# The first half down tile of each pair after the second of seven products, and the first whole down tile's parts ahead of the last gating

**Profile.** One profiled execution on the slowest core, in us unless ns is written; L12 is line 12 of the kernel. 1 busy time (PEld: TensorE's weight loads), 2 busy tenths in 40 slices (PEclk: granted clock), 3 DMA queues, 4 the chain that ended last, 5 costly groups with the idle time before them and its releaser, 6 DMA issues. The chain is left out here.

```text
span 2545.2 us, 39388 instructions
## 1 busy us (share of the span) xinstructions
PE 2404.7 (94%) x14866; PEld 2133.8 (84%) x14866; DVE 1876.8 (74%) x2797; ACT 1244.9 (49%) x2013; POOL 61.0 (2%) x91
## 2 busy tenths in 40 slices
PE   7998969999899999998999999999999988999998
PEld 4877847888799998886799997899988967999986
DVE  4887578999877775587767775677774796777754
ACT  5345437878635554246345553345552454445541
POOL 0011010000100000000000000000000000000000
PEclk8999989999999999999999999999999999999999
DMA  6774569999823333320322334223333312233232
GB/s 236 280 241 145 222 234 352 410 412 411 331 90 100 108 93 124 103 83 34 99 84 84 116 92 157 67 68 107 95 105 124 94 59 66 69 96 119 84 125 74
DMA packets 312569, 381.50 MB, mean 150 GB/s; under 512 B 16812, under 2 KB 229452, under 8 KB 312278
## 3 DMA queue, kind: packets, MB, share of 16 engines
q1 hardware_dynamic: 302904, 344.59, 39.9%
q0 software_dynamic: 6896, 26.22, 2.7%
q10 hardware_dynamic: 2606, 8.47, 0.8%
HBM read 345.65 MB, written 33.57 MB: 149 GB/s over the span
## 5 line engine op out<-in xcount | busy, mean ns | idle before, releaser
L1740 PE MATMUL PS<-xT_hi,w_part_hi 128*128 128x256 f32 (+1 forms) x1472 | 436.3, 296 | 10.2 <-DVE w_part_lo L1736 4.5
L1742 PE MATMUL PS<-xT_hi,w_part_lo 128*128 128x256 f32 (+1 forms) x1472 | 431.0, 293 | 0.0
L1741 PE MATMUL PS<-xT_lo,w_part_hi 128*128 128x256 f32 (+1 forms) x1472 | 431.0, 293 | 0.0
L2243 DVE TENSOR_TENSOR w_part_lo<-w_raw,w_part_hi 128x512 fp32r<-128x512 f32 x504 | 329.2, 688 | 88.9 <-ACT w_part_hi L2117 88.3
L2117 ACT ACTIVATE w_part_hi<-w_raw 128x512 fp32r<-128x512 f32 x504 | 293.6, 622 | 176.1 <-DVE w_raw L2246 135.6
L1740 PEld LDWEIGHTS PS<-xT_hi,w_part_hi 128*128 128x128 f32 x1472 | 282.2, 192 | 24.2 <-DVE w_part_lo L1736 6.1
L1741 PEld LDWEIGHTS PS<-xT_lo,w_part_hi 128*128 128x128 f32 x1472 | 282.6, 192 | 6.5 <-issue 0.2
L1742 PEld LDWEIGHTS PS<-xT_hi,w_part_lo 128*128 128x128 f32 x1472 | 282.4, 192 | 5.2
L1741 PE MATMUL PS<-x_sums,w_part_hi 128*128 128x256 f32 x864 | 244.5, 283 | 0.0
L1742 PE MATMUL PS<-x_sums,w_part_lo 128*128 128x256 f32 x864 | 244.4, 283 | 0.0
L1740 PE MATMUL PS<-x_sums,w_part_hi 128*128 128x256 f32 x864 | 244.3, 283 | 0.0
(11 more groups left out here) (549 smaller groups left out, 5360.1 us busy)
## 6 DMA issues: line engine op xcount, KB each, us to landing
expert_w_raw<-in_w SPq DMA_DIRECT2D x136, 512.0 KB, 7.5
w_raw<-in_ffn_w_gate SPq DMA_DIRECT2D x144, 256.0 KB, 3.1
w_raw<-in_ffn_w_up SPq DMA_DIRECT2D x144, 256.0 KB, 3.5
w_raw<-in_w SPq DMA_DIRECT2D x68, 512.0 KB, 7.7
w_raw<-in_w_in SPq DMA_DIRECT2D x56, 512.0 KB, 4.6
w_raw<-in_ffn_w_down SPq DMA_DIRECT2D x52, 512.0 KB, 4.4
head_rows<-in_ffn_w_down SPq DMA_DIRECT2D x36, 512.0 KB, 5.1
late_raw<-in_w_ada SPq DMA_DIRECT2D x32, 512.0 KB, 5.5
```

Source lines behind the costliest of these rows:

```text
L1740: nc.tensor.matmul(out, a[0][a_at], b[0][b_at], start=first, stop=False, skip_group_check=True)
L1741: nc.tensor.matmul(out, a[0][a_at], b[1][b_at], start=False, stop=False, skip_group_check=True)
L1742: return nc.tensor.matmul(out, a[1][a_at], b[0][b_at], start=False, stop=last, skip_group_check=True)
L2243: V.tensor_tensor(part_lo, part_source(i, step, g), part_hi.bitcast(f32), ALU.subtract).then_inc(z["lo"], 1)
```

**Starting point.**

| what | us |
| --- | --- |
| time, median of three runs | 2546.85 |
| the profiled execution's own time | 2547.06 |
| its span in the profile | 2545.2 |
| TensorE busy in the span | 2404.7 (94%) |
| VectorE busy | 1876.8 (74%) |
| ScalarE busy | 1244.9 (49%) |

**Computes.**

```python
SEQ, D_MODEL, D_FF, DEPTH_2 = 512, 1024, 2816, 2

def _swiglu(x, wg, wu, wd):
    return (jax.nn.silu(x @ wg) * (x @ wu)) @ wd

for l in range(DEPTH_2):
    h = 0.5 * _swiglu(x, ffn_w_gate[l, 0], ffn_w_up[l, 0], ffn_w_down[l, 0])
    x = _layernorm_2(ALPHA * x + h, ln_g[l, 0], ln_b[l, 0])
    ...
    h = 0.5 * _swiglu(x, ffn_w_gate[l, 1], ffn_w_up[l, 1], ffn_w_down[l, 1])
    x = _layernorm_2(ALPHA * x + h, ln_g[l, 2], ln_b[l, 2])
```

**Modification.** In each pair `DOWN_A` goes between P4 and P1 instead of after P1, in the numbers of the ring and in the programs of TensorE, ScalarE and VectorE. On ScalarE the third product's second upper part now follows the upper part of the gated rows of the pair before, and on VectorE its lower part follows the second sum of weights and the lower part of those rows. After the last pair, ScalarE and VectorE make the parts of the first whole down tile before the last gating instead of after it.

```diff
-            P2, P4, P1, DOWN_A, P5, P6, P3, P7, DOWN_B = 0, 2, 4, 6, 7, 9, 11, 13, 15
+            P2, P4, DOWN_A, P1, P5, P6, P3, P7, DOWN_B = 0, 2, 4, 5, 7, 9, 11, 13, 15
...
# ScalarE
                     for i in range(N_PAIRS + 1):
                         more = i < N_PAIRS
+                        if not more:
+                            split_hi(TD(N_PAIRS))
                         if i:
                             silu_of(i - 1, 0)
...
                         if more:
+                            hi(i, DOWN_A, 0)
                             hi(i, P1, 0)
-                            hi(i, P1, 1)
                         if i:
                             h_hi_of(i - 1, 1)
                         if more:
-                            hi(i, DOWN_A, 0)
+                            hi(i, P1, 1)
                             copied(i, P4, in_t2, 1, lower)
...
-                    for d in range(N_PAIRS, N_DOWN):
+                    for d in range(N_PAIRS + 1, N_DOWN):
                         split_hi(TD(d))
# VectorE
                     for i in range(N_PAIRS + 1):
                         more = i < N_PAIRS
+                        if not more:
+                            split_lo(TD(N_PAIRS))
                         if i:
                             add_2(i - 1)
...
                             summed(i, "a22", "a21", "a22", ALU.add)
+                            lo(i, DOWN_A, 0)
                             lo(i, P1, 0)
-                            lo(i, P1, 1)
                         if i:
                             gated(i - 1, 1)
...
                             summed(i, "a21", "a11", "a21", ALU.subtract)
-                            lo(i, DOWN_A, 0)
                         if i:
                             h_lo_of(i - 1, 1)
                         if more:
+                            lo(i, P1, 1)
                             lo(i, P5, 0)
...
-                    for d in range(N_PAIRS, FC // 2 + 3):
+                    for d in range(N_PAIRS + 1, FC // 2 + 3):
                         split_lo(TD(d))
# TensorE
                         seventh(i, P4, in_t2, True)
-                        seventh(i, P1, in_r)
                         if i == 0:
                             pe.wait_ge(z["x_ready"], x0 + 4)
                         down_early(i, DOWN_A)
+                        seventh(i, P1, in_r)
                         pe.wait_ge(z["copied"], copies0 + 4 * i + 1)
```

**Estimate beforehand.** TensorE was taken as the limit where the change acts, with 4.1 us waits at four stage ends. Saving 16.4 us less 3 us of costs gives 13.4 us: 2533.5 us, 8 times in 10 between 2529.5 and 2540.5.

**Effect.** Run time went down by 1.0%.

The time fell from 2546.9 to 2523.24 us (medians of six runs each; the six of after lie between 2516.15 and 2523.79), a ratio of 0.990 with a 95% interval of 0.9887 to 0.9912: 23.7 us faster. The profiled execution of after took 2518.84 us, with a span of 2517.0.

A forecast was written before the change was run, and what follows sets the result against it.

The forecast's parts named there:

- the wait is a matter of order: End of each feed-forward stage's nine pairs: TensorE waits 4.1 us for the first whole down tile because of order alone.
- the saving is 4 x 4.1 = 16.4 us: Ends of the four feed-forward stages: whole tile's parts ahead of the last gating save nearly 4 x 4.1 = 16.4 us.
- delaying the gating by about 1 us: After the last pair: gating pushed back about 1 us, second whole tile ready near 2462, costing up to 1 us.
- the earlier half tile makes TensorE wait for its load: First pair of each stage: half down tile ready 2230.8, asked for at 2230.3; 0.5 us in each of four, 2 us.
- The later pairs: Pairs after each stage's first: the half tile's load is early enough and the parts keep within their slack.
- the strongest way to slower: VectorE, every pair: third product's parts split around the second weight sum make it late; 18 us, about 2552 us; slower 0.04.
- the first term: Ends of the four feed-forward stages: the wait for the first whole down tile removed, saving nearly 4 x 4.1 = 16.4 us.
- the same sum: Whole kernel: 16.4 us saved, less 3 us for the early half tile and second whole tile, gives 13.4 us.

**Why the prediction had the right cause and too small a gain.**

The main cause of the measured 23.7 us: at the end of each of the four feed-forward stages TensorE no longer idles for 4.1 us until the first whole down tile has its lower part, and so no longer runs 9 to 14 of the tile's first matmuls at half its clock or near it. The ends of the stages are 6.0 to 7.2 us shorter, 26.1 us in all; with that tile's move alone the kernel took 2521.76 us, with the half tile's move alone 2550.8 us, against 2546.32 for the kernel before, measured beside them.

- That the wait is a matter of order, since the tile's weights and its place are there before the last gating: right. The tile's lower part is done 1.6 us before TensorE comes to it, and the wait is gone in all four stages.
- That the saving is 4 x 4.1 = 16.4 us: this is the step that failed. It counted the idle time and took the work behind it as unchanged. In the trace before, the granted clock goes from 1.00 to 0.50 after that pause, which are 2.4 and 1.2 GHz, and matmuls that start 0.23 us apart elsewhere start 0.43 us apart for some 3.5 to 6 us. The term measures 26.1 us, 9.7 more. Kept busy with 17 useless matmuls per stage during the same wait, the kernel before ran these stages at a clock of 1.00 throughout and took 2539.67 us, and the ends of its stages were 8.5 us shorter, so the pause itself brought the clock down. The Trainium skill's page "TensorE: Matmul & The Clock Gate", in the section "Part 1: The HAM clock gate (the "warmup" mystery)", says that the gate has two states, of 1.2 and 2.4 GHz, and goes by how busy the engine has been; the traces agree, with 0.50 after the pause and 1.00 where the pause was filled. Of the 9.7 us the lower clock is thus 8.5; the other 1.2 are 0.3 us a stage of starting again, since with the wait filled a stage's end is still 4.4 us longer than after the change, and the idle time was 4.1.
- That delaying the gating by about 1 us may cost up to 1 us at the second whole tile: the delay was right (0.9 us, against the start of the last half down tile), but it cost nothing. The second tile is done 0.4 us before it is asked for.
- That the earlier half tile makes TensorE wait for its load in the first pair of each stage, 2 us in all: the first pairs are 1.9 us longer by the traces, but only 1.3 us of that is this wait, and 0.6 us a short one at the sixth product that wasn't forecast, so the close agreement of this term is luck. The later pairs keep their 25.8 us. With the half tile's move alone the kernel got 1.8 to 6.6 us slower: that move brought nothing.
- That the strongest way to slower was VectorE being late in every pair: it didn't happen; the seven pairs from the first silu to the eighth pair's take 180.6 us before and after.

With the right size of the first term the same sum is 26.1 - 1.9 = 24.2 us, 2522.7 us, half a microsecond from the median, which is closer than the runs of one kernel agree (2516.15 to 2523.79 us after). The rows needed were in the trace before: the windows behind the wait show the clock, and the page's mean of the down tiles' matmuls, 395 to 399 ns, is above the 0.39 us that each takes away from the wait, and the page shows 16.4 us of idle time in the same group.

**What to carry to other kernels.**

Where the engine that bounds a kernel waits, look at the granted clock and the spacing of its instructions behind the wait too, and price the wait with what the lower clock costs there: here 4.1 us of idle time cost 6.0 to 7.2 us. Work that the bounding engine needs next belongs ahead of work that it needs one tile later, on each engine that runs in order. Where such a wait can't be removed, filling it can be worth something by itself: 6.7 us here (4.3 to 9.7).

**What the runs showed of the hardware that was not expected.**

After the same pause of 4.1 us the number of slow matmuls differs from stage to stage, 9, 12, 14 and 9, and with it the loss, 1.6 to 2.8 us by the ends of the stages. It is also not bound to the pause's own time: in the last stage the clock was at 1.00 for all of the pause and fell only when the work had begun again (its second matmul took 0.39 us, the fourth 0.63 us), while in the second and third stages it was at 0.50 from the first matmul on.

Stretches that the change doesn't touch vary between executions: the one with the first mixer took 295.1 to 297.4 us and the one with the second 292.9 to 295.3 us in five profiled executions of five kernels. The granted clock differs with them: it was at 0.50 for 13.7 us of the first mixer's stretch in the two executions where that took 297.4 and 296.6 us, and for 6.8 us in the two where it took 295.1 us. That fits the spread of after's runs, where the fastest, 2516.15 us, has a mean granted clock of 0.985 and the slowest, 2523.79 us, of 0.981; that it is its cause was not tried.
